# A hybrid decoder step on one core: prompt compression with moving weights, and norm roots as logarithm and exponential

**Profile.** One profiled execution on the slowest core, in us unless ns is written; L12 is line 12 of the kernel. 1 busy time (PEld: TensorE's weight loads), 2 busy tenths in 40 slices (PEclk: granted clock), 3 DMA queues, 4 the chain that ended last, 5 costly groups with the idle time before them and its releaser, 6 DMA issues. The chain is left out here.

```text
span 1833.4 us, 22894 instructions
## 1 busy us (share of the span) xinstructions
PE 1605.6 (88%) x8053; PEld 1234.2 (67%) x8053; DVE 759.3 (41%) x1821; ACT 504.2 (28%) x919; POOL 108.2 (6%) x147
## 2 busy tenths in 40 slices
PE   6989999998987998989999999996675888888686
PEld 3877787777765786878768767765353655566375
DVE  3057776776676102001541460451652333344313
ACT  3133233323331100021331332332441233333102
POOL 0011112111210000000010001001000000000000
PEclk7989999999997997998997997996786999999888
DMA  5075435543460340242052015004005544442111
GB/s 174 3 208 164 141 93 164 161 143 92 135 192 26 105 124 1 70 104 69 1 117 57 24 44 130 23 0 133 6 1 160 143 134 120 116 116 70 47 56 47
DMA packets 141544, 170.20 MB, mean 93 GB/s; under 512 B 46532, under 2 KB 108348, under 8 KB 141132
## 3 DMA queue, kind: packets, MB, share of 16 engines
q1 hardware_dynamic: 130120, 129.38, 24.4%
q0 software_dynamic: 11344, 39.79, 7.9%
HBM read 149.20 MB, written 24.32 MB: 95 GB/s over the span
## 5 line engine op out<-in xcount | busy, mean ns | idle before, releaser
L273 PE MATMUL psum<-arena 128*128 128x260 f32 x1536 | 356.2, 390 | 7.4 <-DMA arena<-in_ssd_w_in 7.4
L1484 PE MATMUL psum<-arena 128*128 128x260 f32 x1408 | 335.3, 396 | 7.8 <-DMA arena<-in_nsa_w_in 5.4
L273 PEld LDWEIGHTS psum<-arena 128*128 128x128 f32 x1536 | 291.8, 192 | 60.4 <-DMA arena<-in_ssd_w_in 7.8
L1484 PEld LDWEIGHTS psum<-arena 128*128 128x128 f32 x1408 | 271.2, 196 | 64.4 <-issue 12.5
L326 PE MATMUL psum<-arena 128*128 128x128 f32 (+9 forms) x1367 | 198.2, 289 | 96.5 <-DVE arena L1763 24.0
L326 PEld LDWEIGHTS psum<-arena 128*128 128x128 f32 (+9 forms) x1367 | 154.3, 148 | 148.3 <-issue 57.9
L1053 PE MATMUL psum<-arena 128*128 128x260 f32 x656 | 149.4, 390 | 8.8 <-PEq L593 6.9
L1053 PEld LDWEIGHTS psum<-arena 128*128 128x128 f32 x656 | 127.0, 194 | 31.0 <-issue 9.6
L1190 PE MATMUL psum<-arena 128*128 128x252 f32 x512 | 123.8, 404 | 5.4 <-ACT arena L1185 5.4
L1190 PEld LDWEIGHTS psum<-arena 128*128 128x128 f32 x512 | 103.7, 205 | 22.3 <-issue 4.8
L1688 ACT ACTIVATE arena<-arena 128x128 f32<-128x128 f32 (+3 forms) x128 | 71.9, 562 | 131.6 <-DVE arena L1780 126.8
(11 more groups left out here) (261 smaller groups left out, 1740.1 us busy)
## 6 DMA issues: line engine op xcount, KB each, us to landing
arena<-in_cache_kv SPq DMA_DIRECT2D x128, 256.0 KB, 4.1
arena<-in_ssd_w_in SPq DMA_DIRECT2D x16, 1024.0 KB, 5.4
arena<-in_nsa_w_in SPq DMA_DIRECT2D x16, 1024.0 KB, 5.2
arena<-scr_rows POOLq DMA_DIRECT2D x16, 520.0 KB
arena<-in_ssd_w_in SPq DMA_DIRECT2D x16, 512.0 KB
arena<-scr_rows POOLq DMA_DIRECT2D x8, 1024.0 KB, 6.5
arena<-in_state_ssm POOLq DMA_DIRECT2D x16, 512.0 KB, 6.9
out_ssm_sample<-arena POOLq DMA_DIRECT2D x16, 512.0 KB, 7.0
```

The source lines that it names most:

```text
L273: mm = nc.tensor.matmul(psum[:, b + h, 0:HALF], w[:, k, n % 2 * P:(n % 2 + 1) * P], xn[:, k, h * HALF:(h + 1) * HALF], start=(k == 0), sto ...
L1484: mm = nc.tensor.matmul(psum[:, pair + h, 0:HALF], w[:, k, at * P:(at + 1) * P], xn[:, k, h * HALF:(h + 1) * HALF], start=(k == 0), stop=( ...
```

**Old kernel.**

- runs, median: 1839.0 us
- profiled execution: 1834.96 us
- its span, first to last instruction: 1833.4 us
- TensorE (PE) busy: 1605.6 us
- weight loads (PEld) busy: 1234.2 us
- VectorE (DVE) busy: 759.3 us
- ScalarE (ACT) busy: 504.2 us
- granted TensorE clock, mean: 0.907

**Task.**

```python
def rmsnorm(x, w):
    y = x * rsqrt(mean(x * x, -1) + 1e-6)
    return y * w

# ssd_layer: 8 groups of 256 channels, each with its own norm before w_out
yg = yg * rsqrt(mean(yg * yg, -1) + 1e-6)

# nsa_layer, for keys and values (t = 0, 1), 4 key heads, 31 blocks of the prompt
def compress(k, pe, w1, w2, n_blocks):           # block c: rows 16c .. 16c + 31
    blk = k[:, idx] + pe                         # 32 rows x 64 channels
    return silu(flat(blk) @ w1) @ w2             # 2048 -> 128 -> 64
```

**Patch.** The norms: the multiply-add and the reciprocal on VectorE go. ScalarE computes Ln(ssq / n + eps) straight out of PSUM, with eps from a new column `epsc`, and then Exp(-0.5 * that). In the SSD turns both stand at the end of the turn, behind the Square; the root at the head of the next turn goes. The compression: the 31 strided cells become the stationary operand and the 128 columns of `w1` move; keys and values write partitions 0 to 30 and 32 to 62 of one bank, in alternation. The hidden rows therefore come out with the blocks on the partitions; ScalarE copies them to `hraw`, TensorE transposes, and the Silu reads the transposed form. The tile `nxt(1)` is cut into its two halves around the transpose.

```diff
 # setup block (project_out likewise, with its own names and only the wait for ssq)
+            act.wait_ge(ssq_done, 1)
+            act.wait_ge(eps_done, 1)
+            nc.scalar.activation(std.rearrange("p (h t) -> p h t", h=2), halves(psum, 6), ACT.Ln, bias=epsc,
+                                 scale=1.0 / D).then_inc(var_done, 1)
             act.wait_ge(var_done, 1)
-            nc.scalar.activation(std, std, ACT.Sqrt).then_inc(std_done, 1)
+            nc.scalar.activation(rstd, std, ACT.Exp, scale=-0.5).then_inc(std_done, 1)
...
-            dve.wait_ge(ssq_done, 1)
-            nc.vector.tensor_scalar(std..., halves(psum, 6), 1.0 / D, EPS, ALU.mult, ALU.add).then_inc(var_done, 1)
             dve.wait_ge(std_done, 1)
-            s.link(nc.vector.reciprocal(rstd, std))
...
 # SSD turn, ScalarE
-                if not first:
-                    nc.scalar.activation(gstd, gstd, ACT.Sqrt).then_inc(stdg_done.sem, 1)
...
                 nc.scalar.activation(ytmp, y, ACT.Square).then_inc(sqg_done.sem, 1)
+                act.wait_ge(ssg_full.sem, ssg_full.at(i, 1))
+                if not first:
+                    act.wait_ge(yt_done.sem, yt_done.at(i, 0))
+                nc.scalar.activation(gstd..., halves(psum, 6), ACT.Ln, bias=epsc,
+                                     scale=1.0 / 256).then_inc(varg_done.sem, 1)
                 act.wait_ge(varg_done.sem, varg_done.at(i, 1))
+                nc.scalar.activation(gstd, gstd, ACT.Exp, scale=-0.5).then_inc(stdg_done.sem, 1)
 # SSD turn, VectorE: the reciprocal in normalise goes, and at the end of the turn
-                dve.wait_ge(ssg_full.sem, ssg_full.at(i, 1))
-                s.post(nc.vector.tensor_scalar(gstd..., halves(psum, 6), 1.0 / 256, EPS, ALU.mult, ALU.add), varg_done)
...
 # NSA turn, TensorE
-                for t in range(2):
-                    for j in range(16):
-                        mm = nc.tensor.matmul(psum[:, 6, t * NCP:(t + 1) * NCP], w1[:, t, j, :],
-                                              kcs[:, t, 2 * j:2 * j + 16 * (NCP - 1) + 1:16], start=(j == 0), stop=(j == 15))
+                for j in range(16):
+                    for t in range(2):
+                        mm = nc.tensor.matmul(psum[t * 32:t * 32 + NCP, 6, 0:P],
+                                              kcs[:, t, 2 * j:2 * j + 16 * (NCP - 1) + 1:16], w1[:, t, j, :],
+                                              start=(j == 0), stop=(j == 15))
                 mm.then_inc(hid_full.sem, 1)
-                nxt(1)
+                nxt(1, 0)
+                pe.wait_ge(hraw_out.sem, hraw_out.at(i, 1))
+                tr(psum[:, 7, P:P + 64], hraw[0:64, :], 64).then_inc(hidt_full.sem, 1)
+                nxt(1, 1)
                 pe.wait_ge(hid_out.sem, hid_out.at(i, 1))
...
 # NSA turn, ScalarE
                 act.wait_ge(hid_full.sem, hid_full.at(i, 1))
+                nc.scalar.activation(hraw[0:64, :], psum[0:64, 6, 0:P], ACT.Copy).then_inc(hraw_out.sem, 1)
+                act.wait_ge(hidt_full.sem, hidt_full.at(i, 1))
                 for t in range(2):
-                    ins = nc.scalar.activation(hid[:, t, :], psum[:, 6, t * NCP:(t + 1) * NCP], ACT.Silu,
+                    ins = nc.scalar.activation(hid[:, t, :], psum[:, 7, P + t * 32:P + t * 32 + NCP], ACT.Silu,
                                                bias=pebias[:, t:t + 1])
```

More of the change, by code:

```diff
@@ L222, in _build @@
     xn = take(KT * T).rearrange("p (k t) -> p k t", k=KT)
+    epsc = take(1)
     base_all = arena.at
@@ L311, in _build @@
         "sq_done", "ssq_done", "var_done", "std_done", "xn_done"))
-    rel_mask = sem("rel_mask")
+    rel_mask, eps_done = sem("rel_mask"), sem("eps_done")
     summed = sem("summed")
@@ L316, in _build @@
                          "acst_done", "last_done", "te_done", "dec_done"))
-    act_setup, dve_setup = sig("act_setup"), sig("dve_setup", 3)
+    act_setup, dve_setup = sig("act_setup"), sig("dve_setup", 2)
     pieces = [(a, min(a + 512, b)) for lo, b in ((CB_F, CB_S), (CB_S, CB_W)) for a in range(lo, b, 512)]
@@ L497, in _ @@
             nc.vector.memset(rel[32:33, :], NEG).then_inc(rel_mask, 1)
+            nc.vector.memset(epsc, EPS).then_inc(eps_done, 1)
             for k in range(1, KT):
@@ L502, in _ @@
                 nc.vector.tensor_tensor(sumsq0, xn[:, 0, :] if k == 1 else sumsq0, xn[:, k, :], ALU.add).then_inc(summed, 1)
-            dve.wait_ge(ssq_done, 1)
-            nc.vector.tensor_scalar(std.rearrange("p (h t) -> p h t", h=2), halves(psum, 6), 1.0 / D, EPS,
-                                    ALU.mult, ALU.add).then_inc(var_done, 1)
             dve.wait_ge(std_done, 1)
@@ L581, in _build @@
         sig("gated"), sig("sqg_done"), sig("ssg_full"), sig("varg_done"), sig("stdg_done"), sig("yt_done"))
-    dve_own, dve_x, dve_bc, dve_norm = sig("dve_ssd", 14), sig("dve_x", 2), sig("dve_bc", 2), sig("dve_norm")
+    dve_own, dve_x, dve_bc = sig("dve_ssd", 14), sig("dve_x", 2), sig("dve_bc", 2)
     CB_ = PR_CB
@@ L841, in turn @@
                 nc.scalar.activation(ytmp, y, ACT.Square).then_inc(sqg_done.sem, 1)
+                act.wait_ge(ssg_full.sem, ssg_full.at(i, 1))
+                if not first:
+                    act.wait_ge(yt_done.sem, yt_done.at(i, 0))
+                nc.scalar.activation(gstd.rearrange("p (h t) -> p h t", h=2), halves(psum, 6), ACT.Ln, bias=epsc,
+                                     scale=1.0 / 256).then_inc(varg_done.sem, 1)
                 act.wait_ge(varg_done.sem, varg_done.at(i, 1))
+                nc.scalar.activation(gstd, gstd, ACT.Exp, scale=-0.5).then_inc(stdg_done.sem, 1)
             act.wait_ge(raw_zero, 1)
@@ L892, in normalise @@
             def normalise(g):
-                s = Steps(dve, dve_norm)
-                s.turn(g)
                 dve.wait_ge(stdg_done.sem, stdg_done.at(g, 1))
-                s.link(nc.vector.reciprocal(gstd, gstd))
                 for q in range(2):
@@ L900, in normalise @@
                                                          ALU.mult, ALU.mult)
-                s.post(ins, yt_done)
-                s.turn(g)
+                ins.then_inc(yt_done.sem, 1)
             def turn(i, j, more=True, first=False):
@@ L1005, in turn @@
                 s.link(nc.vector.tensor_tensor(y, y, zs, ALU.mult), gated)
-                dve.wait_ge(ssg_full.sem, ssg_full.at(i, 1))
-                s.post(nc.vector.tensor_scalar(gstd.rearrange("p (h t) -> p h t", h=2), halves(psum, 6), 1.0 / 256, EPS,
-                                               ALU.mult, ALU.add), varg_done)
                 s.turn(i)
@@ L1032, in project_out @@
         full, added = sem(f"{name}_full"), sem(f"{name}_added")
-        sq, summed, ssq, var, sd, rs, xnd = (sem(f"{name}_{x}") for x in ("sq", "summed", "ssq", "var", "sd", "rs", "xn"))
+        sq, summed, ssq, var, rs, xnd = (sem(f"{name}_{x}") for x in ("sq", "summed", "ssq", "var", "rs", "xn"))
         with nc.Block() as block:
@@ L1075, in _ @@
                         extra["scalar"](act)
+                act.wait_ge(ssq, 1)
+                nc.scalar.activation(std2.rearrange("p (h t) -> p h t", h=2), halves(psum, 2), ACT.Ln, bias=epsc,
+                                     scale=1.0 / D).then_inc(var, 1)
                 act.wait_ge(var, 1)
-                nc.scalar.activation(std2, std2, ACT.Sqrt).then_inc(sd, 1)
+                nc.scalar.activation(rstd2, std2, ACT.Exp, scale=-0.5).then_inc(rs, 1)
                 if "scalar_last" in extra:
@@ L1096, in _ @@
                 accumulate(KT - 1)
[L1097 to L1101, removed]
                 dve.wait_ge(rs, 1)
@@ L1331, in _build @@
     hid = take(2 * NCP).rearrange("p (t c) -> p t c", t=2)
+    hraw = take(P)
     kct = take(NCP)
@@ L1505, in turn, with nxt @@
             def turn(i, more=True, first=False):
-                def nxt(n):
+                def nxt(n, part=None):
                     if more:
-                        project(i + 1, n)
+                        project(i + 1, n, part=part)
                 nxt(0)
```

4 lines of the change are left out of this document (3 added, 1 removed).

**Outcome.** The edit saved 2.8% of the run time.

| | before | after |
|---|---|---|
| runs, median | 1838.76 us (1837.17 to 1839.18) | 1787.69 us (1784.86 to 1788.48) |
| ratio, 95% interval | | 0.9724 (0.9697 to 0.9751) |
| profiled execution | 1834.96 us | 1787.77 us |
| granted TensorE clock, mean | 0.907 | 0.919 |

The forecast was 1789. By medians the kernel lost 51.1 us; the profiled executions differ by 47.2. So a difference of a few us between two profiles can be one of executions and not of kernels.

A forecast was written before the change was run, and what follows sets the result against it. TensorE, busy 88% of the span, was taken as the bound. -6.5 + 1.25 - 4.7 - 8.4 - 26.9 - 6.2 + 1.35 = -50.1 from 1834.96 gives 1784.9, plus 4.0 for the median: 1789; range 1778 to 1797, chance 0.60.

The forecast's parts named there:

- Bare places: Setup's norm, last group's norm and last norm: Ln and Exp take 2.7 instead of 4.85 us, 3 x 2.15 = 6.5 saved.
- Norm after the SSD output: Reciprocal is covered there, but a ScalarE copy that 64 one-column matmuls wait for comes later: 1.25 us lost.
- Head of the SSD turns: `taps_bc` starts earlier, `xdtT` is done near 291.1, TensorE ready at 293.2: two turns' stalls go, 4.7 us saved.
- The small wait for L817: The smaller of TensorE's two waits for the copy L817 goes: 6.5 - 5.63 = 0.9 us saved.
- ScalarE's head chain: SSD turns: B and C ready at least 2.0 us before TensorE asks; rival: costlier table changes overrun it, 1806, chance 0.08.
- Last SSD turn: With `yT` written right behind `xdtT`, TensorE's 5.63 us idle and the 1.9 us of low clock behind it go: 7.5 saved.
- Compression: Four compressions with moving weights, two halves beside each other at 0.069 us a record: 23.6 instead of 50.50, 26.9 saved.
- rival of halves in turn: Compression halves don't overlap, 0.11 us a record, 34 instead of 23.6 us: kernel 1801; chance 0.20 together with low clock.
- Strided loads bind: Rival: 31 cells 64 bytes apart load like 128 columns, compression and next tile gain nothing: 1822; chance 0.05.
- slower rival: Compression loads don't overlap their own matmuls; it decides from 0.265 us a record, at 0.4 the kernel takes 1874; chance 0.04.
- The tile behind, and what was added: Tile after compression at higher clock: 6.2 us saved; added copy, transpose, Silu: 0.6 lost in turns 0 to 2, 0.75 in turn 3.
- Ln and Exp share a set: Rival: one table load serves both functions, 4 x 1.28 us less, kernel 1784; chance 0.03.

The follow-up runs named there:

- e5: The changed kernel run once more, nothing altered: 1787.27 us, ratio 0.9721 to the kernel before.
- e6: Changed kernel with GpSimd's last-SSD-turn product behind the state chain, and pe's transpose and copy ahead of the norm's sums: 1776.96 us, ratio 0.9664.
- e10: Changed kernel with one more single-column Ln and Exp, so two more table loads, at the end of every SSD turn: 1791.02 us, ratio 0.9747.
- e3: Changed kernel with GpSimd's product in the last SSD turn waiting until VectorE's chain for the state is done: 1785.01 us, ratio 0.9705.
- e4: Changed kernel with the compression's loops exchanged, all 16 key steps first, then all 16 value steps, no alternation: 1798.11 us, ratio 0.9788.
- e8: Changed kernel with the 31 compression cells read side by side instead of 64 bytes apart (other cells, same shapes): 1787.71 us, ratio 0.9731.

**Why the prediction was right, point by point.**

- *Bare places.* 2.15 each was forecast, and the chain came out as written: 0.69, 1.28, 0.64, Ln's own load early. The last norm gained 2.17 (first transpose 4.67 after the start of the sums, 6.84 before). The last group's norm gained 3.27, because the sums themselves took 2.02 instead of 3.12 at a higher granted clock (0.96 and 0.54); that part is no gain of the change, as in e5 the same sums took 3.68. The setup gained 1.58 up to the first projection: the chain gave 2.17, but it began 0.3 later, and the matmuls behind it took 0.3 longer.
- *Norm after the SSD output.* 1.25 lost was forecast; the wait went from 1.40 to 2.73, 1.33. Right, but taken as the price of the roots. e6 shows that it is the place of one copy in ScalarE's list, and that the 1.40 was no more necessary.
- *Head of the SSD turns.* 4.7 in turns 3 and 5: they are shorter by 2.53 and 2.70, 5.2 (sums to sums 60.73 and 60.67 instead of 63.26 and 63.37). The small wait for L817 was put at 0.9: turn 6 is shorter by 1.23. The gap at the loop's jump did not simply move along: it grew from 5.07 to 6.99. The forecast had 2.1 us to spare (291.1 against 293.2), and this growth of 1.9 nearly used them up; that the stall went nearly whole (0.17 is left) is luck of that margin. What ends the gap I don't know. ScalarE's Silu do not: in e10 they come 3.0 later, and the gap is 7.13.
- *ScalarE's head chain.* Room of 2.0 us "at the least" was forecast; it is 3.4 in turn 2, and e10, which takes 3.0 of it, moves no turn but the last. There TensorE waited 1.5 for B and C before and waits 1.0 now. By the Trainium skill (ScalarE: Activation LUTs, "What ACT_TABLE_LOAD costs") a change with its drain takes about twice a row's 1.28; e10 disagrees, with its two loads and two activations end to end in 3.0.
- *Last SSD turn: the step that failed.* "5.63 + 1.9 = 7.5 saved" came out as 3.1 in the execution profiled, and as 2.5 to 6.6 in the five other profiles in which VectorE's chain stops (turns of 55.97 to 51.89 against 58.49 before). The stall and its low clock went, and L711 runs 1.89. But GpSimd's product, which lay beside the stall before, now falls upon VectorE's chain, which begins 10.0 us after the states' load is issued (525.70 to 535.68) instead of 18.4 (536.03 to 554.42): 2.9 us for VectorE, 3.36 for TensorE, then, in four of the six profiles, eight slow records. In e3 the same turn takes 49.79, 8.7 less than the 58.49 before: the forecast's 7.5 was there to be had. I named the waits that come next (L982, the Square), and did not ask what GpSimd, seen in the earlier trace rows as the stretcher of the scaled rows, would be beside afterwards. The Trainium skill (SBUF — State Buffer, "Who interferes with whom") says that a VectorE instruction with both inputs in SBUF contends with a GpSimd instruction that reads SBUF, and one with at most one SBUF input, outside certain fast modes, does not. The trace agrees: beside the same product L941 (two) takes 3.34, L945 (one, the other in PSUM) 0.42.
- *Compression.* 26.9 saved was forecast, 31.2 measured (29.5 in e5, whose last compression ran slower). The mechanism, two halves beside each other, is shown by e4; the size was off: the 0.069 of the earlier trace rows is 1.10 / 16, and holds the last product's own 0.27; the other 15 go at 0.055, and that is the pace here. The rival of halves in turn had 1801; e4, which is that rival made, took 1798. "Strided loads bind" is out by e8, and so is the slower rival: no record came near 0.265.
- *The tile behind, and what was added.* -6.2 and +0.6 in turns 0 to 2 were forecast, -4.8 together measured (7.53 in each, against 8.80, 9.03 and 9.59). The 0.75 of turn 3 came out as 0.70 (1.31 from the last record to L1532, 0.61 before). No wait for the hidden copy in turns 0 to 2. Not forecast: TensorE now reaches the strips in turn 0 before their transfer does, waits 1.17, and the next tile takes 8.97 instead of 7.29: 2.85 given back.
- *Ln and Exp share a set:* they don't; each place has both loads.
- *Untouched stages.* The tail of turn 3 and the samples took 5.0 more, the first stages 1.9 less. In the tail the same eight records behind the softmax (L1566) took 3.68 at a granted clock of 0.50, where L1563 took 2.14 at 0.89, and 32 records of the samples' hidden layer (L1186, L1190 before) 9.38 at 0.74 for 7.57 at 0.92: the clock fell at other places than before. It does so between executions of one kernel too: from the last compression to the end 563.3 us here, 566.4 in e5. No experiment here aims at where it falls; that stays open, and so does some 3 us of the sum in any single execution.

**What to carry to other kernels.**

When a stall goes, list every engine that worked beside it, the ones off the path too, and look what they will be beside afterwards; here an unhurried GpSimd product took back 2.1 to 6.2 us of the 8.7 that the end of a stall was worth, and one wait on it gave that back in the time line. Where a matmul has few columns on one side, make that side stationary, and let consecutive products write different groups of 32 partitions: here the first brought 19.0 us and the second 12.2 more. A loss of a microsecond behind a slower root may be only a small copy queued in the wrong place.

**What the hardware showed unexpectedly.**

Products of 31 columns and 128 moving go at 0.105 us a record one after the other, 0.057 in two groups of partitions, 0.031 in four: the pace follows the number of groups almost in full, with loads that take 0.13 to 0.17 us each (medians in two groups and in four) and all use the same 128 rows. A 64-byte stride lengthens such a load from 0.109 to 0.132 us without changing the pace. And a blocked VectorE instruction shows as a long one, not as a wait: only its length against its 23 likes gave it away, while TensorE's wait behind it was put down to "issue".
